# Hybrid encoder block on eight cores: six late weights' low halves are made earlier and stored to DRAM

## The chip, the cores and the metric

The kernel runs on the 8 cores of one Trainium2 chip. Every core runs the same program on its own 2 x 128 token rows; no core waits for another. The metric is the device time of the slowest core in microseconds (us). Engines are named as in the profile: PE (TensorE), DVE (VectorE), ACT (ScalarE), POOL (GpSimd), SP (SyncE, which here only issues DMAs).

## What is computed

One residual block over `x` (2048 tokens x 1024 channels), all in float32:

```python
h = rmsnorm(x, norm_pre_g)
u_c, z_c, q, k, v, z_a, g = split_cols(h @ w_in)
y_c = conv_branch(u_c, z_c, ...)              # GLU, causal depthwise conv of width 31, LayerNorm, SiLU, projection
o   = diff_attention(q, k, v, lam, ...)       # 4 heads, 2 softmax maps each, ALiBi, block-causal mask
y_a = (o * silu(z_a)) @ w_attn_proj
gates = sigmoid(g)                            # two gates per channel
mixed = gates[0] * y_c + gates[1] * y_a
out = x + rmsnorm(mixed @ w_out, norm_post_g)
```

## The kernel before

Each core holds two tiles of 128 tokens for which it computes everything, and computes the keys and values of all 16 tiles of 128 tokens itself. A float32 product is made of three products of rounded operands: every operand `a` is split into `hi` (rounded by ACT to the format that PE multiplies fast) and `lo = a - hi` (DVE, `subtract_high`, L1156), and PE adds hi x hi, lo x hi and hi x lo (`three`, L1721).

The program is written by hand: each engine has one fixed list of steps, and semaphores tie them. PE works through `middle_jobs` and `last_jobs`, each job filling one of eight PSUM banks in turn; a bank is claimed again only when its content has been drained. The order on PE is: input projections and gates (to about 155 us), the keys of tile groups 0 and 1 with the conv branch, `conv_out_rows` (to about 200 us), the values of tiles 4 to 7, then for groups 2 and 3 the transposed norms (`turn_norms(g)`, L1841), the keys by columns (`key_columns(g, h)`, L1833) and the values (`token_rows`, L1721). `turn_norms(g)` on PE needs `rstd` of all tiles below 4(g + 1). For a tile t this comes from SP's `load_rows(t)` (L582), ACT's `measure(t)` (L787, a square with a running sum) and three small POOL operations (`make_rstd`, L1096 to L1104). `rows_late` has two buffers, used in turn. SP's `turn_rstd(g)` takes the transposed norms to DRAM and back as a broadcast, which DVE's `scale_columns` needs.

Then come the eight attention steps s = 0 to 7 (L1940 scores, L1803 transposes, L1960 probabilities times values), one (token tile, head) each: DVE adds the distances and takes the maximum (L1333), ACT makes the exponentials (L1000), DVE subtracts the maps (L1363), PE transposes, ACT copies (`copy_probs`, L1010), PE multiplies. After them `attention_out` (weights: late chunks 0 to 3), DVE's `mix` (L1394, L1397) with the gates and the conv result brought back from DRAM (`load_back`, L715, L717), the transposes of `mixed` and `project_mixed` (weights: late chunks 4 to 11), and the last norm.

The twelve late weight chunks (128 x 1024, 512 KB each) are loaded by SP's `load_late(n)` (L680) during the attention, into places that the keys of a head have left once its scores are made. ACT makes `late_hi` (L1038, order in `LATE_IN_STEP`), DVE `late_lo` (`split_late`). DVE does chunks 4 to 9 only after `copy_attention(0)`, between the steps of the tail. SP issues everything in one queue: a wait in SP's list holds all that stands behind it. SP's list in the middle is: spill of the conv result (L654), x of tile 8, rows 10, x 9, rows 11, x 14, rows 12, x 15, `turn_rstd(2)`, rows 13 to 15, x 12, x 13, `turn_rstd(3)`.

## Time and profile before

| | before |
|---|---|
| median of 3 runs | 410.09 us (409.82 to 410.41) |
| the profiled execution | 411.52 us |
| its span, from the first to the last instruction (core 2, the slowest) | 409.7 us |
| spans of the eight cores | 405.6 to 409.7 us, granted clock 0.997 to 0.999 |
| busy: PE, DVE, ACT, POOL | 397.5, 280.4, 197.1, 57.8 us |
| DMA | 61.98 MB, mean 151 GB/s |

Each row of the profile's page and of the answers drawn from the trace comes from this one execution. A timeline row gives the start, the time taken, the engine, the line of the kernel, what is written and read, how many instructions are merged, and in brackets how long the engine was idle before it and what released it. A row of the view of one tile gives the number of instructions, their shortest, median and longest duration in ns and the first and last start; for a DMA that duration is its issue on SP, and a second row gives the time from issue to landing. A row of the table of windows gives the length of the window, the busy time and instruction count of PE, PEld (weight loads), DVE, ACT and POOL, the granted clock of PE, the busy share of the DMA engines and GB/s.

### The profile page before, as it was taken

The page shows a single profiled execution, that of the slowest core. Times are in us where ns is not written, and L with a number is a line of the kernel's source. Part 1 is how long each engine was busy: PE and PEld are TensorE (multiplying, and loading weights), DVE is VectorE, ACT ScalarE, POOL GpSimd, SP SyncE. Part 2 cuts the span into 40 slices and gives each one's busy share as a digit, 9 for nine tenths or more (in the row PEclk, how much of TensorE's full clock was granted, in tenths as well). Part 3 has the DMA queues.
Part 4 walks back from the last instruction along what each step waited for, and adds up shares of the span by engine and source line. Part 5 has one row for each costly group of instructions (what it writes and reads, how often), then busy time and mean ns, then how long its engine had stood idle before and what let it go on. Part 6 is the DMA issues. An engine that isn't in the chain of part 4 may idle for free.

```text
span 409.7 us, 5517 instructions; the slowest of 8 cores (405.6 to 409.7 us)
## 1 busy us (share of the span) xinstructions
PE 397.5 (97%) x2075; PEld 338.7 (83%) x2075; DVE 280.4 (68%) x466; ACT 197.1 (48%) x298; POOL 57.8 (14%) x93
## 2 busy tenths in 40 slices
PE   7999999999999999999999999999999999999994
PEld 7989988888887888888888888888888878798783
DVE  1866999999979879636423163258548999989342
ACT  3756978718465363256044251122124786865120
POOL 0002204362013000300021020100000121323000
PEclk9999999999999999999999999999999999999999
DMA  7999764835786576100384411120120531665011
GB/s 182 311 342 329 259 222 160 269 124 174 223 304 237 205 260 229 52 2 0 92 297 176 129 53 51 53 61 16 53 77 26 187 97 49 234 188 204 22 53 52
DMA packets 23987, 61.98 MB, mean 151 GB/s; under 512 B 3084, under 2 KB 8472, under 8 KB 23832
## 3 DMA queue, kind: packets, MB, share of 16 engines
q1 hardware_dynamic: 22808, 60.32, 44.3%
q10 hardware_dynamic: 1152, 1.30, 1.4%
q8 instruction: 17, 0.28, 0.3%
q14 instruction: 10, 0.08, 0.1%
HBM read 55.31 MB, written 4.20 MB: 145 GB/s over the span
## 4 chain that ended last, share of the span: by engine, by line
PE 65%; DVE 15%; ACT 7%; DMA 6%; issue 4%; SPq 1%; POOL 0%; DVEq 0%; POOLq 0%; ACTq 0%
PE banks L1721 42%; PE banks L1833 16%; DMA b_raw<-w_early 4%; PE banks L1803 3%; ACT scores L1000 3%; PE banks L1940 2%; DVE w_lo L1156 2%; DVE kv_lo L1190 2%; PE banks L1960 2%; DMA w_raw<-w_early 2%; DVE conv_out L1237 2%; SPq L531 1%; DVE late_lo L1156 1%; DVE scores L1333 1%; ACT probs_t L1010 1%
## 5 line engine op out<-in xcount | busy, mean ns | idle before, releaser
L1721 PE MATMUL banks<-kv_hi,x_parts 128*128 128x512 f32 x320 | 98.7, 389 | 0.0
L1721 PEld LDWEIGHTS banks<-kv_hi,x_parts 128*128 128x128 f32 x320 | 59.9, 188 | 12.3
L1721 PE MATMUL banks<-kv_lo,x_parts 128*128 128x512 f32 x160 | 62.3, 389 | 0.0
L1833 PE MATMUL banks<-x_parts,kv_hi 128*128 128x512 f32 x192 | 59.5, 391 | 0.0
L1156 DVE TENSOR_TENSOR w_lo<-w_raw,w_hi 128x1024 fp32r<-128x1024 f32 x36 | 43.2, 1218 | 9.2 <-ACT w_hi L767 6.9
L1237 DVE SCALAR_TENSOR_TENSOR conv_out<-conv_in,small_all,conv_out 128x256 f32<-128x256 f32 x120 | 49.0, 476 | 0.0
L767 ACT CAST w_hi<-w_raw 128x1024 fp32r<-128x1024 f32 x32 | 33.0, 1046 | 19.1 <-DMA w_raw<-w_early 19.0
L1833 PEld LDWEIGHTS banks<-x_parts,kv_hi 128*128 128x128 f32 x192 | 35.7, 188 | 7.5
L1833 PE MATMUL banks<-x_parts,kv_lo 128*128 128x512 f32 x96 | 37.4, 389 | 0.0
L1721 PEld LDWEIGHTS banks<-kv_lo,x_parts 128*128 128x128 f32 x160 | 30.0, 188 | 6.3
L1000 ACT ACTIVATE scores<-scores,neg_max 128x1024 f32<-128x1024 f32 (+1 forms) x16 | 25.2, 1577 | 16.6 <-DVE neg_max L1342 16.6
L1156 DVE TENSOR_TENSOR x_parts<-x_raw,x_parts 128x1024 fp32r<-128x1024 f32 x16 | 19.3, 1222 | 19.1 <-ACT x_parts L782 19.1
L1721 PE MATMUL banks<-w_hi,own_hi 128*128 128x512 f32 x80 | 31.7, 396 | 0.6 <-DVE w_lo L1156 0.6
L840 ACT CAST keys<-k_rows 64x512 fp32r<-64x512 f32 x24 | 14.9, 619 | 35.2 <-DVE k_rows L1299 34.9
L1721 PE MATMUL banks<-w_hi,own_lo 128*128 128x512 f32 x80 | 31.5, 394 | 0.0
L1721 PE MATMUL banks<-w_lo,own_hi 128*128 128x512 f32 x80 | 31.5, 394 | 0.0
L1249 DVE TENSOR_SCALAR values<-banks,value_scale 128x512 f32<-128x512 f32 x16 | 12.0, 749 | 27.1 <-PE banks L1721 18.8
L782 ACT CAST x_parts<-x_raw 128x1024 fp32r<-128x1024 f32 x16 | 16.8, 1048 | 24.3 <-DMA x_raw<-x_cols 24.1
L1940 PE MATMUL banks<-keys,q_parts 128*128 128x512 f32 x96 | 25.9, 406 | 0.3 <-DVE row_max L1333 0.3
L1308 DVE TENSOR_TENSOR keys<-k_rows,keys 64x512 fp32r<-64x512 f32 x24 | 16.5, 686 | 12.5 <-ACT keys L840 12.2
L1096 POOL TENSOR_SCALAR mean_sq<-ssq 128x1 f32<-128x1 f32 x16 | 10.1, 633 | 101.4 <-ACT rows_late L787 58.6
L1960 PE MATMUL banks<-values,probs_t 128*128 128x128 f32 x192 | 23.1, 275 | 0.0
(181 smaller groups left out, 759.8 us busy)
## 6 DMA issues: line engine op xcount, KB each, us to landing
w_raw<-w_early SPq DMA_DIRECT2D x32, 512.0 KB, 6.3
x_raw<-x_cols SPq DMA_DIRECT2D x16, 512.0 KB, 4.1
late_raw<-w_late SPq DMA_DIRECT2D x12, 512.0 KB, 4.2
kv_raw<-w_early SPq DMA_DIRECT2D x8, 512.0 KB, 13.7
rows_early<-x_rows SPq DMA_DIRECT2D x8, 512.0 KB, 5.9
rows_late<-x_rows SPq DMA_DIRECT2D x8, 512.0 KB, 5.1
w_raw<-w_early SPq DMA_DIRECT2D x8, 256.0 KB, 9.3
b_raw<-w_early SPq DMA_DIRECT2D x4, 512.0 KB, 16.3
```

What stands on the lines that cost most here:

```text
L767: nc.scalar.copy(w_hi[slot][:, :], w_raw[slot][:, :]).then_inc(w_hi_ready, 1)
L782: nc.scalar.copy(x_high(t), x_raw[SLOT[t]][:, :, :]).then_inc(x_hi_ready, 1)
L840: nc.scalar.copy(keys[rows, h, m, group_columns(g)], k_rows[rows, n % 2, :]).then_inc(kt_hi_ready, 1)
L1000: nc.scalar.activation(row, row, ACT.Exp, bias=neg_max[:, s % 2, m:m + 1], scale=slope(step_head(s)), accum_out=row_sum[:, s, m:m + 1]).th ...
L1156: nc.vector.tensor_tensor(out, raw, high.bitcast(F32), ALU.subtract).then_inc(signal, 1)
L1237: nc.vector.scalar_tensor_tensor(out=dst, in0=src, scalar=taps[:, c, tap:tap + 1], in1=dst, op0=ALU.mult, op1=ALU.add).then_inc(conv_step, 1)
L1308: done = nc.vector.tensor_tensor(keys[low, h, m, group_columns(g)], k_rows[high, n % 2, :], keys[high, h, m, group_columns(g)].bitcast(F32 ...
L1721: done = nc.tensor.matmul(out, a, w, start=first and part == 0, stop=last and part == 2)
L1803: done = nc.tensor.transpose(out[:, j * width:(j + 1) * width], source, ident[:, :])
L1833: done = nc.tensor.matmul(out.rearrange("p (a b n) -> p a b n", a=2, b=2), w[:, k, cols], x, start=k == 0 and part == 0, stop=k == KD - 1 ...
L1940: done = nc.tensor.matmul(out[:, half * BANK:(half + 1) * BANK], q_parts[:, s % 2, m, part, :], keys[:, step_head(s), m, block * BANK:(blo ...
L1960: done = nc.tensor.matmul(out[:, 0:P], probs_t[s][:, k, :], values[:, k, step_head(s) * P:(step_head(s) + 1) * P], start=k == 0, stop=k == ...
```

## The change

The low halves of late chunks 4 to 9 (`SPILLED`) are made earlier. During the keys and values of groups 2 and 3, SP loads each of these chunks into a staging place, ACT makes the high half there (`stage_high`), DVE the low half (`stage_low`), and SP stores the low half to the new DRAM tensor `late_low`. The staging places are the parts of `keys` that hold the last key group, so the first writes of that group wait for the last two stores. There are two stages, used in turn. In the attention `load_late(n)` issues a second load for these chunks, of the stored low half, right behind the raw one; ACT makes the high half from the raw one as before, and DVE no longer makes the low half. The raw tile now lies in the place of the high half. PE waits for `late_hi` and for the pair's loads.

```diff
+SPILLED = tuple(range(CHUNKS, CHUNKS + 6))
+OWN_LOW = tuple(n for n in range(LATE_CHUNKS) if n not in SPILLED)
+STAGES = 2
...
+    staged_raw = [in_strips(f"staged_raw{u}", 2 * u) for u in range(STAGES)]
+    staged_lo = [in_strips(f"staged_lo{u}", 2 * u, F32R) for u in range(STAGES)]
+    staged_hi = [in_strips(f"staged_hi{u}", 2 * u + 1, F32R) for u in range(STAGES)]
...
     def wait_late_split(engine, chunk):
-        engine.wait_ge(late_lo_ready, chunk + 1)
+        if chunk in SPILLED:
+            engine.wait_ge(late_hi_ready, chunk + 1)
+            engine.wait_ge(late_lo_loaded[SPILLED.index(chunk) // 2], 32)
+        else:
+            engine.wait_ge(late_lo_ready, OWN_LOW.index(chunk) + 1)
...
+        def load_stage(n):
+            k = SPILLED.index(n)
+            if k >= STAGES:
+                wait_stored(sp, SPILLED[k - STAGES])
+            sp.dma_start(staged_raw[k % STAGES], stage_columns(n)).then_inc(stage_loaded[k % STAGES], 16)
+
+        def store_stage(n):
+            k = SPILLED.index(n)
+            sp.wait_ge(stage_lo_ready, k + 1)
+            sp.dma_start(dram["late_low"][k].rearrange("p (m c) -> p m c", m=MAPS).bitcast(F32),
+                         staged_lo[k % STAGES].bitcast(F32)).then_inc(stage_stored[k % STAGES], 16)
...
         sp.dma_start(dram["conv_spill"], gate_c[:, :, :]).then_inc(conv_spilled, 16)
+        load_stage(4)
+        load_stage(5)
         load_x(8)
         load_rows(10)
         load_x(9)
+        store_stage(4)
         load_rows(11)
         load_x(14)
+        store_stage(5)
+        load_stage(6)
         load_rows(12)
         load_x(15)
+        load_stage(7)
         turn_rstd(2)
-        for t in (13, 14, 15):
-            load_rows(t)
+        store_stage(6)
+        load_rows(13)
+        store_stage(7)
+        load_stage(8)
+        load_rows(14)
+        load_stage(9)
+        load_rows(15)
+        store_stage(8)
+        store_stage(9)
         load_x(12)
...
             sp.dma_start(late_raw[n][:, :], dram["w_late"][n, :, :]).then_inc(late_loaded[n], 16)
+            if n in SPILLED:
+                wait_stored(sp, n)
+                sp.dma_start(late_lo[n][:, :].bitcast(F32), dram["late_low"][SPILLED.index(n)].bitcast(F32))\
+                    .then_inc(late_lo_loaded[SPILLED.index(n) // 2], 16)
...
+        def stage_high(n):
+            k = SPILLED.index(n)
+            act.wait_ge(stage_loaded[k % STAGES], 16 * (k // STAGES + 1))
+            nc.scalar.copy(staged_hi[k % STAGES], staged_raw[k % STAGES]).then_inc(stage_hi_ready, 1)
...
         measure(10)
+        stage_high(4)
         split_x(9)
+        stage_high(5)
         measure(11)
         split_x(14)
         measure(12)
         split_x(15)
+        stage_high(6)
         turn_norms(2)
+        stage_high(7)
         measure(13)
         split_columns(2, 0)
         measure(14)
         split_columns(2, 1)
+        stage_high(8)
         measure(15)
         split_columns(2, 2)
+        stage_high(9)
         split_columns(2, 3)
...
+        def stage_low(n):
+            k = SPILLED.index(n)
+            dve.wait_ge(stage_hi_ready, k + 1)
+            u = k % STAGES
+            subtract_high(staged_lo[u], staged_raw[u], staged_hi[u], stage_lo_ready)
...
         scale_values(5)
+        stage_low(4)
         split_x(9)
+        stage_low(5)
         scale_values(6)
         split_x(14)
         scale_values(7)
         split_x(15)
+        stage_low(6)
+        stage_low(7)
         for h in range(N_HEADS):
             scale_columns(2, h)
             split_columns(2, h)
+            if h == 2:
+                stage_low(8)
+        stage_low(9)
...
         split_attention(0)
-        split_late(4)
-        split_late(5)
         invert_sum(STEPS - 1)
...
         gate_out(STEPS - 2)
-        split_late(6)
-        split_late(7)
         dve.wait_ge(gate_back_loaded[0], 32)
         dve.wait_ge(conv_back_loaded[0], 16)
         mix(0, 0)
         mix(0, 1)
-        split_late(8)
         split_mixed(0)
-        split_late(9)
         split_late(10)
```

In addition `split_columns(3, 0)` on ACT and on DVE waits first for the stores of chunks 8 and 9 (`wait_stored`).

## Rows read from the trace of the kernel before

**Rows 1.** The page: busy time of the engines, share of the span, instructions.

```profile
PE 397.5 (97%) x2075; PEld 338.7 (83%) x2075; DVE 280.4 (68%) x466; ACT 197.1 (48%) x298; POOL 57.8 (14%) x93
```

**Rows 2.** Table of windows, whole core: one of the middle, one of the tail.

```profile
220.00:240.00 20.00, 20.00 (x90) 16.50 (x89) 6.20 (x8) 8.37 (x14) 3.06 (x9) 1.00 0.41 137
...
370.00:380.00 10.00, 9.38 (x62) 8.26 (x60) 8.67 (x11) 4.02 (x8) 3.60 (x3) 1.00 0.52 182
```

**Rows 3.** Timeline of PE in the tail: the last two instructions that waited.

```profile
357.51 1.12 PE L1803 MATMUL banks<-ident,probs 128*128 128x128 f32 x8 [0.39 <-ACT probs_t L1010]
...
372.70 0.66 PE L1803 MATMUL banks<-ident,mixed 128*128 128x128 f32 x4 [0.62 <-DVE mixed L1397]
```

**Rows 4.** Timelines of ACT, POOL and PE: tile 11's measure, its rstd, the transpose.

```profile
216.71 1.06 ACT L787 ACTIVATE rows_late<-rows_late 128x1024 f32<-128x1024 f32 x1 [0.84 <-DMA rows_late<-x_rows]
...
218.22 0.55 POOL L1099 TENSOR_TENSOR rstd<-mean_sq,minus_half 128x1 f32<-128x1 f32 x1
...
222.24 0.27 PE L1841 MATMUL banks<-ident,rstd 128*4 128x128 f32 x1
```

**Rows 5.** Timeline of SP's issues: the spill of the conv result.

```profile
201.66 0.33 SPq L654 DMA_DIRECT2D conv_spill<-gate_c  x1
```

**Rows 6.** View of the tile rows_late: loads of tiles 10, 11, 12.

```profile
L582 SPq DMA_DIRECT2D rows_late<-x_rows x1: 432/432/432, 206.5 to 206.5; - x1
DMA to landing us min/median/max: 5.7/5.7/5.7
...
L582 SPq DMA_DIRECT2D rows_late<-x_rows x1: 690/690/690, 211.9 to 211.9; - x1
...
L582 SPq DMA_DIRECT2D rows_late<-x_rows x1: 432/432/432, 217.4 to 217.4; - x1
DMA to landing us min/median/max: 4.2/4.2/4.2
```

**Rows 7.** Table of windows: two stretches with full DMA engines.

```profile
205.00:210.00 5.00, 5.00 (x24) 4.13 (x22) 0.75 (x1) 1.60 (x4) 2.02 (x6) 1.00 1.02 342
...
365.00:367.00 2.00, 2.00 (x10) 1.69 (x9) 2.00 (x2) 1.16 (x2) 1.59 (x2) 1.00 0.98 246
```

**Rows 8.** View of the tile late_raw: the subtractions of the low halves.

```profile
L1156 DVE TENSOR_TENSOR late_lo<-late_raw,late_hi x12: 1212/1217/1221, 306.8 to 377.2; 128x1024 fp32r<-128x1024 f32 x12
```

**Rows 9.** Timeline of DVE in the tail: chunks 4 and 5, the first mixing.

```profile
362.22 2.35 DVE L1156 TENSOR_TENSOR late_lo<-late_raw,late_hi 128x1024 fp32r<-128x1024 f32 x2
...
369.91 0.69 DVE L1394 TENSOR_TENSOR mixed<-banks,gate_back 128x512 f32<-128x512 f32 x1
```

**Rows 10.** Timeline of ACT: high halves of 6 and 7, copies behind them.

```profile
354.43 1.99 ACT L1038 CAST late_hi<-late_raw 128x1024 fp32r<-128x1024 f32 x2
...
356.78 1.07 ACT L1010 COPY probs_t<-banks 128x512 f32<-128x512 f32 x2
```

**Rows 11.** View of the tile late_raw: issues of chunks 6 and 7.

```profile
L680 SPq DMA_DIRECT2D late_raw<-w_late x2: 333/382/432, 347.4 to 347.8; - x2
DMA to landing us min/median/max: 5.7/6.2/6.6
```

**Rows 12.** View of the tile conv_back: the first of its two loads.

```profile
L717 SPq DMA_DIRECT2D conv_back<-conv_spill x1: 433/433/433, 361.9 to 361.9; - x1
DMA to landing us min/median/max: 5.4/5.4/5.4
```

**Rows 13.** Table of windows at the span's end.

```profile
404.00:406.00 2.00, 0.05 (x1) 0.00 (x0) 1.12 (x3) 0.69 (x2) 0.55 (x1) 1.00 0.00 0
...
408.00:409.70 1.70, 0.00 (x0) 0.00 (x0) 0.00 (x0) 0.00 (x0) 0.00 (x0) 0.65 0.41 155
```

**Rows 14.** Timelines of SP and PE: last spreading of step 5, its scores.

```profile
328.33 2.52 SPq L692 DMA_DIRECT2D q_parts<-q_lo  x4
...
334.46 1.17 PE L1940 MATMUL banks<-keys,q_parts 128*128 128x512 f32 x4
```

More of the change, by code:

```diff
@@ L395, in program, with in_strips @@
     late_lo = [mem.at(f"late_lo{n}", at[1], [P, D_MODEL], F32R) for n, at in enumerate(late_at)]
-    late_raw = [mem.at(f"late_raw{n}", at[1], [P, D_MODEL]) for n, at in enumerate(late_at)]
+    late_raw = [mem.at(f"late_raw{n}", at[0 if n in SPILLED else 1], [P, D_MODEL]) for n, at in enumerate(late_at)]
+    def in_strips(name, head, dtype=F32):
+        strips = mem.at(name, strip[2 * head] + (SEQ - GROUP * P) * 4, [P, 5, BANK], dtype)
+        return strips[:, 0:5:4, :]
+    staged_raw = [in_strips(f"staged_raw{u}", 2 * u) for u in range(STAGES)]
+    staged_lo = [in_strips(f"staged_lo{u}", 2 * u, F32R) for u in range(STAGES)]
+    staged_hi = [in_strips(f"staged_hi{u}", 2 * u + 1, F32R) for u in range(STAGES)]
     attn_hi = mem.at("attn_hi", ro + 16 * KB, [P, OWN, CT, P], F32R)
@@ L454, in program @@
     late_hi_ready, late_lo_ready = sem("late_hi_ready"), sem("late_lo_ready")
+    stage_loaded = [sem(f"stage_loaded{u}") for u in range(STAGES)]
+    stage_stored = [sem(f"stage_stored{u}") for u in range(STAGES)]
+    stage_hi_ready, stage_lo_ready = sem("stage_hi_ready"), sem("stage_lo_ready")
+    late_lo_loaded = [sem(f"late_lo_loaded{u}") for u in range(len(SPILLED) // 2)]
     post_g_loaded, gate_back_loaded = sem("post_g_loaded"), [sem(f"gate_back_loaded{i}") for i in range(OWN)]
@@ L481, in wait_late_split, with stage_columns, wait_stored @@
     def wait_late_split(engine, chunk):
-        engine.wait_ge(late_lo_ready, chunk + 1)
+        if chunk in SPILLED:
[3 more added lines that the diff above has]
+            engine.wait_ge(late_lo_ready, OWN_LOW.index(chunk) + 1)
+    def stage_columns(n):
+        return dram["w_late"][n].rearrange("p (m c) -> p m c", m=MAPS)
+    def wait_stored(engine, n):
+        k = SPILLED.index(n)
+        engine.wait_ge(stage_stored[k % STAGES], 16 * (k // STAGES + 1))
     def wait_used(engine, n):
@@ L837, in split_columns @@
             wait_drained(act, ("kt", g, h))
+            if g == KEY_GROUPS - 1 and h == 0:
+                for late_chunk in SPILLED[-STAGES:]:
+                    wait_stored(act, late_chunk)
             for m in range(MAPS):
@@ L1304, in split_columns @@
             dve.wait_ge(kt_hi_ready, MAPS * (n + 1))
+            if g == KEY_GROUPS - 1 and h == 0:
+                for late_chunk in SPILLED[-STAGES:]:
+                    wait_stored(dve, late_chunk)
             for m in range(MAPS):
@@ L1317, in scale_query @@
             nc.vector.tensor_tensor(rows, rows, cols, ALU.mult).then_inc(q_scaled, 1)
+        def stage_low(n):
+            k = SPILLED.index(n)
+            dve.wait_ge(stage_hi_ready, k + 1)
+            u = k % STAGES
+            subtract_high(staged_lo[u], staged_raw[u], staged_hi[u], stage_lo_ready)
         def split_query():
@@ L2093 @@
     dram["rstd_rows"] = nc.dram_tensor("rstd_rows", (TILES, P), F32, kind="Internal").ap()
+    dram["late_low"] = nc.dram_tensor("late_low", (len(SPILLED), P, D_MODEL), F32R, kind="Internal").ap()
     dram["conv_spill"] = nc.dram_tensor("conv_spill", (P, OWN, D_MODEL), F32, kind="Internal").ap()
```

## The prediction

> **What bounds the kernel now.** I read the page first: TensorE (PE) is busy for 397.5 us of a span of 409.7 us [rows 1]. An engine that is 97% busy is the bound, so an edit on another engine can gain only where PE now waits for it, and it costs as soon as it makes PE wait. The table of windows shows where this is so: between 190 and 300 us PE has no gap at all (220 to 240 us stands for these stretches), while from 370 to 380 us it is idle for 0.62 us [rows 2]. The timeline of PE names the two last gaps: 0.39 us at 357.1 us, where the transposes of the probabilities wait for ScalarE's copy, and 0.62 us at 372.1 us, where the second transpose group of `mixed` waits for VectorE [rows 3]. After 373 us PE runs to its last product without a wait. The execution shown took 411.52 us, 1.8 us more than its span; the median of the three runs is 410.09 us. Differences are worked out on the span and then put on the median.
>
> **What the change takes away.** Six subtractions `late_lo` of 1.22 us each [rows 8], 7.3 us of VectorE, leave the tail. Only those ahead of `mix(0, 0)` can be worth anything: chunks 4 and 5 run at 362.22 us and 6 and 7 end just before the mixing, which starts at 369.91 us [rows 9]. What is late next decides the gain. Without 4 and 5, `subtract_maps(7)` still waits for the exponentials of step 7, so it starts only some 0.5 us earlier; without 6 and 7 the mixing could start at about 367.3 us, unless its transfers are later. `conv_back(0)` lands at 361.93 + 5.4 = 367.3 us now [rows 12]. Either way PE's gap of 0.62 us closes if the mixing starts by 369.3 us, 0.62 us earlier than now. That is the whole gain: 0.62 us, as PE waits for nothing else behind it. Chunks 8 and 9 free VectorE where PE does not wait: nothing.
>
> **What it adds in the middle.** Six loads of 512 KB, six stores, six ScalarE copies of about 1.0 us (two take 1.99 us in [rows 10]) and six subtractions of 1.22 us [rows 8]. VectorE and ScalarE have the room, 6.20 and 8.37 us busy in 20 [rows 2], so their work is free. Their place in the queues is not. The point to watch is `turn_norms(2)` on PE at 222.24 us, which needs `rstd` of tile 11, ready at 218.22 + 0.55 = 218.77 us [rows 4]: a slack of 3.5 us. That `rstd` comes from `measure(11)`, whose rows SP loads with `load_rows(11)`, issued at 211.9 us [rows 6]. The change puts `store_stage(4)` ahead of this load on SP, and the store waits for `stage_low(4)`, which waits for `stage_high(4)`, which stands on ScalarE behind `measure(10)`. So a load that waited only for a free buffer now waits for a chain through three engines:
>
> First, `load_stage(4)` and `(5)` are issued after the spill of 201.66 us [rows 5] and ahead of `load_x(8)` and `load_rows(10)`. The DMA engines are full there: 342 GB/s at a share of 1.02 from 205 to 210 us [rows 7]. Another 2 x 524 KB at 342 GB/s is 3.07 us. The rows of tile 10 now land at 206.5 + 5.7 = 212.2 us [rows 6]; they would land at 215.25 us.
> Second, `measure(10)` holds ScalarE for 1.06 us and its accumulator read, 1.15 us in all (to 216.4 us), `stage_high(4)` ends at 217.45, `stage_low(4)` 1.22 us later at 218.7, and the store takes SP some 0.4 us. `load_rows(11)` goes out at 219.1 us, 7.2 us later than now.
> Third, a row load behind another transfer of 512 KB, with the engines otherwise free, takes 4.2 us (tile 12, issued 0.4 us behind an x tile) [rows 6]: 223.3 us. From the start of `measure(11)` at 216.71 to the ready `rstd` at 218.77 are 2.06 us [rows 4]: 225.4 us.
>
> PE would begin `turn_norms(2)` at 225.4 instead of 222.24 us: a stall of 3.2 us. As PE is the bound and has no later gap that such a shift could fill (its tail waits for engines that themselves wait for PE), it goes to the end in full.
>
> The bounds of this term: if the two extra loads fitted into gaps, tile 10 would land as now, `load_rows(11)` would go out at 216.1 us and `rstd` be ready at 222.4 us, a stall of 0.2 us. Full engines also moved less: 246 GB/s at a share of 0.98 in the tail [rows 7], by which the two loads take 4.26 us; with that and the 5.7 us of tile 10's load [rows 6] in place of 4.2 it is 3.2 + 1.2 + 1.5 = 5.9 us. I take 3.2, since its rate is that of the very stretch.
>
> The trace shows row loads of 4.2 and 5.7 us in this phase [rows 6], the longer one in the fuller queue. The Trainium skill (DMA: Bandwidth & Descriptors, section "Latency and other measured facts") says that the fixed part of a transfer is mostly the round trip to HBM and grows from 0.2 us on average to 2 us at high load. All eight cores get the added traffic at once, so an estimate by that page puts up to 1.8 us more on the load of tile 11: a stall of 5.0 us.
>
> The rest of the middle has cover. `x` of tile 9 is ready about 2.7 us later, near 219.8 us, still ahead of PE's need at 222.5. `turn_rstd(2)` moves from 226.8 to about 231 us behind `stage_high(6)`, and the keys of group 2 with it, but their banks are wanted only eight jobs later, beyond 266 us. Tiles 13 to 15 are measured by about 248 us for a need at 266 us; `load_x(12)` stands behind `store_stage(9)` at about 253 us, its own condition coming at 253.2 us with the shift. The wait for the last two stores ahead of the keys of group 3 comes some 15 us after they have landed. Cost nothing; if that is wrong, another microsecond or two of the same kind.
>
> **What it adds in the tail.** Six more loads of 512 KB and their issues on SP. Chunks 4 and 5 go out ahead of the query spreading of step 5: SP is 0.86 us later, and the last of these small transfers, now issued at about 330.2 us, would land 0.86 + 1.9 us (their median) later, at 333.0 us; PE takes step 5 at 334.46 us [rows 14]. Covered by some 1.4 us; behind a full queue it could be late by one. Chunks 6 and 7 are tighter: raw 7 lands at 347.83 + 6.6 = 354.4 us now [rows 11] and its `late_hi` starts at about 355.4 us, directly ahead of the copy of the probabilities at 356.78 us [rows 10], for which PE already waits at 357.1 us [rows 3]. The low half of 6 now lies ahead of raw 7. Two neighbouring loads landed 1.3 us apart there (353.1 and 354.4 us) [rows 11], so raw 7 lands at 355.7 us: ScalarE waits 0.35 us, and PE with it. With a gap of 2.1 us (246 GB/s [rows 7]) it is 1.2 us; with none, zero. I take 0.35. After that four transfers of chunks 8 and 9 delay `conv_back(0)` by about 1.2 us, to 368.5 us: still before 369.3 us.
>
> **The sum.** 3.2 - 0.62 + 0.35 = +2.9 us. On the median of 410.09 us: 413.0 us.
>
> **Rivals.**
> *The new chain fits into the slack* (18%). The extra loads share the engines without delaying those behind, or the chain is a microsecond shorter at each step. For it: [rows 7] is a mean, and a later transfer need not wait for all that is ahead of it. Against it: even without any delay the chain eats the slack of 3.5 us to the last tenth. From a stall under 1.0 us the tail's gain cancels it: 0.2 - 0.62 = -0.4, so 409.7 us, or up to 410.9 us. This is the case that is not slower; for a gain beyond 0.2% (0.82 us, about what a measurement of this kernel can tell from no change) PE's gap of 0.62 us is too small, unless the gap at 357.1 us closes too.
> *The transfers cost more than at the rate of the row* (15%). The bottleneck becomes DMA, in the middle and again before the copies of 356.78 us: stall 5.0 to 5.9 us, tail +1.2 - 0.62, so 415.7 to 416.6 us.
> *PE's clock falls in the stall* (7%). PE's last product ends at 404.05 us; the granted clock stands at its full level (2.4 GHz) until 408 us and has a mean of 0.65 in the last 1.7 us [rows 13], so in a pause as long as this one it fell to the lower level (1.2 GHz). With a stall near the upper bound the products behind it could run at half speed at first. The 36 filling products of the start take 6.5 us in all, where 0.14 us each, as for the 8 transposes in 1.12 us [rows 3], would be 5.0: a price of 1.5 us at least, on top of a stall of 5.0 and the tail's -0.3: 416.3 us. The Trainium skill (TensorE: Matmul & The Clock Gate, "What's actually happening") states that the engine is throttled by default and that activity releases it; the trace agrees at the span's end.
>
> **Chances.** The forecast's case, a stall of 1.5 to 4.8 us, 411.2 to 414.6 us: 60%. The three rivals: 18, 15 and 7%. Range with at most 2 in 10 outside: 409.8 to 416.6 us. Slower by over 0.2% (above 410.91 us): 0.60 + 0.15 + 0.07 + a little of the first rival's edge = 0.82. Within 0.2%: 0.14. Faster: 0.04.
>
> **What would show it.** In the profile after: a gap of PE of some 3 us directly ahead of the second transpose of line L1841 (`turn_norms(2)`), released by GpSimd's `rstd`; `load_rows(11)` issued 7 us later, with the subtraction of `stage_low(4)` as what SP waited for; no gap at 372 us; the wait for the copy of the probabilities near 357 us (plus the shift) 0.3 us longer. Wrong would be: no gap ahead of `turn_norms(2)`, which would mean that the loads of chunks 4 and 5 did not delay `load_rows(10)`; or a gap elsewhere in the middle, at the keys of group 2 or at tile 12, which I have at nothing.

## The result, and the profile after

The changed kernel takes 1.0328 times the time before (95% interval 1.0312 to 1.0344): its runs took 422.74, 423.71 and 424.98 us, where the kernel before has a median of 410.18 us. That is 13.5 us more. The forecast was 413.0 us, 2.9 us more, with an upper end of 416.6 us. The direction was right; the size was missed by a factor of more than four, and the time lies outside the range. (Executions with one die at a lower clock are left out of every comparison below.)

The profiled execution took 422.74 us. Its slowest core is core 5. First, lines of the page of the kernel after (span, busy times, two of the forty-slice rows, DMA traffic), to be read against [rows 1].

```profile
span 420.9 us, 5562 instructions; the slowest of 8 cores (415.4 to 420.9 us)
...
PE 399.5 (95%) x2075; PEld 340.4 (81%) x2075; DVE 280.5 (67%) x466; ACT 203.1 (48%) x304; POOL 60.1 (14%) x93
...
PE   8999999999999999999983999999999969999994
...
PEclk9999999999999999999996999999999999999999
...
DMA packets 28115, 71.41 MB, mean 170 GB/s; under 512 B 3372, under 2 KB 8760, under 8 KB 27960
```

PE does the same 2075 instructions in 399.5 us instead of 397.5 us, so nearly all of the loss is idle time. The slices show it in two places: a 3 at 221 to 231 us, with the granted clock at 6 tenths in the same slice, and a 6 at 337 to 347 us. DMA moves 9.4 MB more. The list of PE's waits on core 5 (engine, line and what released it; then us in total, number of waits, the longest) puts numbers on the places:

```profile
PE banks L1927 <- POOL rstd L1174: 8.3, 1, 8.3
PE banks L2026 <- issue: 2.9, 1, 2.9
...
PE banks L1889 <- ACT probs_t L1085: 0.8, 2, 0.4
PE banks L1919 <- DVE x_parts L1231: 0.7, 1, 0.7
PE banks L1889 <- DVE mixed L1482: 0.7, 1, 0.7
```

L1927 is `turn_norms(2)` (L1841 before), L2026 the scores of step 5, L1919 the keys of group 3, L1889 the transposes. The first, second and fourth row have no counterpart in the list of the kernel before. On the other cores the wait at `turn_norms(2)` is 4.9 to 9.1 us and that at step 5 is 0.5 to 2.1 us. PE's timeline on core 5 shows each; its first row is the last product before the long wait. It is to be read against [rows 3, 4, 14].

```profile
219.55 0.39 PE L1807 MATMUL banks<-kv_lo,x_parts 128*128 128x512 f32 x1
228.24 0.37 PE L1927 MATMUL banks<-ident,rstd 128*4 128x128 f32 x1 [8.30 <-POOL rstd L1174]
228.45 1.19 PE L1919 MATMUL banks<-x_parts,kv_hi 128*128 128x512 f32 x2
...
232.18 0.63 PE L1919 MATMUL banks<-x_parts,kv_hi 128*128 128x512 f32 x2
...
346.33 1.18 PE L2026 MATMUL banks<-keys,q_parts 128*128 128x512 f32 x4 [2.88 <-issue]
...
384.09 0.66 PE L1889 MATMUL banks<-ident,mixed 128*128 128x128 f32 x4 [0.67 <-DVE mixed L1482]
```

Two things stand here beside the waits. The nine products from 228.45 to 232.18 us take 3.73 us; nine at the pace of the rest of this stage (0.2275 us from one to the next) take 2.05 us. So the pause cost another 1.7 us after it had ended, at the lower level of PE's clock: the granted clock has a mean of 0.50 and 0.81 in these windows (core 5, 5 us each; columns as in [rows 2]):

```profile
215.00:220.00 5.00, 4.94 (x22) 3.75 (x20) 3.36 (x4) 3.75 (x6) 2.18 (x3) 1.00 0.20 82
220.00:225.00 5.00, 0.00 (x0) 0.00 (x0) 2.68 (x3) 0.39 (x1) 0.94 (x1) 1.00 0.71 184
225.00:230.00 5.00, 1.76 (x5) 1.37 (x6) 0.40 (x1) 2.19 (x3) 1.00 (x3) 0.50 1.03 382
230.00:235.00 5.00, 5.00 (x20) 4.03 (x19) 1.49 (x2) 1.35 (x3) 0.19 (x1) 0.81 0.87 263
```

And the gap of 0.62 us at the mixing [rows 3] is still there, 0.67 us long.

What held `rstd`? The same core's issues on SP:

```profile
199.19 0.33 SPq L697 DMA_DIRECT2D conv_spill<-gate_c  x1
199.56 2.54 SPq L631 DMA_DIRECT2D staged_raw<-w_late  x2
...
206.22 0.33 SPq L613 DMA_DIRECT2D rows_late<-x_rows  x1
209.09 0.33 SPq L598 DMA_DIRECT2D x_raw<-x_cols  x1
219.78 0.58 SPq L636 DMA_DIRECT2D late_low<-staged_lo  x1
220.41 0.59 SPq L613 DMA_DIRECT2D rows_late<-x_rows  x1
...
260.82 5.13 SPq L636 DMA_DIRECT2D late_low<-staged_lo  x2
266.00 1.34 SPq L598 DMA_DIRECT2D x_raw<-x_cols  x2
```

From 209.4 to 219.8 us SP issues nothing: it stands at `store_stage(4)`, and `load_rows(11)` goes out behind that store at 220.41 us. Before, on this same core, it went out at 208.12 us. The chain it waited for is in the timelines of ACT and DVE (core 5): the measure of tile 10, the high half, the low half, and last the measure of tile 11, for whose rows ACT waited 5.74 us.

```profile
216.41 1.06 ACT L847 ACTIVATE rows_late<-rows_late 128x1024 f32<-128x1024 f32 x1 [1.25 <-DMA rows_late<-x_rows]
217.46 1.03 ACT L919 CAST staged_hi<-staged_raw 128x1024 fp32r<-128x1024 f32 x1
...
226.13 1.06 ACT L847 ACTIVATE rows_late<-rows_late 128x1024 f32<-128x1024 f32 x1 [5.74 <-DMA rows_late<-x_rows]
```

```profile
218.53 1.23 DVE L1231 TENSOR_TENSOR staged_lo<-staged_raw,staged_hi 128x1024 fp32r<-128x1024 f32 x1 [1.45 <-ACT staged_hi L919]
```

This is the chain of the forecast, link by link. It is only longer.

Which cores are hit hardest shows a pattern that the forecast did not have. Of cores 0 and 1, 2 and 3, 4 and 5, 6 and 7, one issues the spill of the conv result 1.0 to 1.7 us behind the other. The four that come second (0, 3, 5, 7) wait 8.2 to 9.1 us at `turn_norms(2)`, the four that come first 4.9 to 6.6 us. The kernels below that keep the hold and the traffic of the middle show the same in every pair (7.6 to 8.7 against 5.3 to 6.3 us with the middle alone, 7.9 to 9.3 against 5.2 to 7.3 us with x first). Why the second core of a pair fares worse was not tested.

Now the sum. On core 5, whose span grew by 14.9 us (406.0 to 420.9), the terms are: 8.3 (`turn_norms(2)`) + 1.7 (clock) + 2.9 (step 5) + 0.7 (x of group 3) - 0.4 (a wait for the map subtraction, in the list before and not after) + 1.3 (everything up to the spill, at 197.85 us before and 199.19 us after) = 14.5 us. The last term is no effect of the change that I can show: the start phase differs from core to core and run to run by as much.

### The profile page after: what moved, and what is told of

Its sections match the earlier page's. It is cut to its first block, busy times and chain, and to the rows that moved or that the text cites. A ratio compares the mean times of both kernels' runs of the same rounds, so it can differ in the third digit from the quotient of the medians.

```text
span 420.9 us, 5562 instructions; the slowest of 8 cores (415.4 to 420.9 us)
## 1 busy us (share of the span) xinstructions
PE 399.5 (95%) x2075; PEld 340.4 (81%) x2075; DVE 280.5 (67%) x466; ACT 203.1 (48%) x304; POOL 60.1 (14%) x93
## 4 chain that ended last, share of the span: by engine, by line
PE 58%; DMA 15%; DVE 11%; ACT 7%; issue 6%; POOL 1%; SPq 1%; DVEq 0%; POOLq 0%; ACTq 0%
PE banks L1807 36%; PE banks L1919 10%; DMA rows_late<-x_rows 6%; DMA x_raw<-x_cols 3%; PE banks L1836 3%; PE banks L2026 3%; PE banks L1889 2%; DMA conv_back<-conv_spill 2%; DVE kv_lo L1265 2%; PE banks L2046 2%; DMA late_low<-staged_lo 2%; ACT scores L1075 2%; DVE scores L1418 2%; DMA own_all<-own_first 1%; DVE w_lo L1231 1%
## 5 line engine op out<-in xcount | busy, mean ns | idle before, releaser
L1919 PE MATMUL banks<-x_parts,kv_hi 128*128 128x512 f32 x192 | 60.8, 398 | 0.7 <-DVE x_parts L1231 0.7
L1919 PEld LDWEIGHTS banks<-x_parts,kv_hi 128*128 128x128 f32 x192 | 36.5, 192 | 8.7 <-DVE x_parts L1231 1.1
L1919 PE MATMUL banks<-x_parts,kv_lo 128*128 128x512 f32 x96 | 37.9, 395 | 0.0
L904 ACT CAST keys<-k_rows 64x512 fp32r<-64x512 f32 x24 | 14.8, 618 | 34.3 <-DVE k_rows L1374 34.0
L1171 POOL TENSOR_SCALAR mean_sq<-ssq 128x1 f32<-128x1 f32 x16 | 13.4, 838 | 115.4 <-ACT rows_late L847 75.0
L2026 PE MATMUL banks<-keys,q_parts 128*128 128x512 f32 x96 | 25.9, 406 | 3.2 <-issue 2.9
L1387 DVE TENSOR_TENSOR keys<-k_rows,keys 64x512 fp32r<-64x512 f32 x24 | 16.5, 687 | 17.5 <-ACT keys L904 17.2
L842 ACT CAST x_parts<-x_raw 128x1024 fp32r<-128x1024 f32 x16 | 16.8, 1049 | 20.9 <-DMA x_raw<-x_cols 20.8
L1324 DVE TENSOR_SCALAR values<-banks,value_scale 128x512 f32<-128x512 f32 x16 | 11.9, 748 | 21.8 <-PE banks L1807 11.1
L847 ACT ACTIVATE rows_late<-rows_late 128x1024 f32<-128x1024 f32 x8 | 8.5, 1058 | 36.4 <-DMA rows_late<-x_rows 36.4
```

The lines of the kernel that those rows point to most:

```text
L842: nc.scalar.copy(x_high(t), x_raw[SLOT[t]][:, :, :]).then_inc(x_hi_ready, 1)
L904: nc.scalar.copy(keys[rows, h, m, group_columns(g)], k_rows[rows, n % 2, :]).then_inc(kt_hi_ready, 1)
L1171: nc.gpsimd.tensor_scalar(mean_sq[:, t:t + 1], ssq[:, t:t + 1], 1.0 / D_MODEL, EPS, ALU.mult, ALU.add)\
L1387: done = nc.vector.tensor_tensor(keys[low, h, m, group_columns(g)], k_rows[high, n % 2, :], keys[high, h, m, group_columns(g)].bitcast(F32 ...
L1919: done = nc.tensor.matmul(out.rearrange("p (a b n) -> p a b n", a=2, b=2), w[:, k, cols], x, start=k == 0 and part == 0, stop=k == KD - 1 ...
L2026: done = nc.tensor.matmul(out[:, half * BANK:(half + 1) * BANK], q_parts[:, s % 2, m, part, :], keys[:, step_head(s), m, block * BANK:(blo ...
```

## The experiments

Two theories are held against each other. The holds: loads that the middle needs stand on SP behind stores that wait for a chain of engines, and taking the hold away brings the time back. The traffic: the added megabytes delay every transfer behind them, wherever they stand in the queue. Each predicts another time when one part is undone.

### One hold undone: rows of tile 11 ahead of the store

```diff
         load_x(9)
-        store_stage(4)
         load_rows(11)
+        store_stage(4)
```

> The changed kernel with one swap in SP's list: load_rows(11) goes out ahead of store_stage(4), everything else is as changed. Theory A (the stall of 4.9 to 9.1 us ahead of turn_norms(2) comes from the row load that is held behind the wait of the store): load_rows(11) goes out some 11 us earlier, behind x of tile 9 only; what is left is the later landing of x 8, rows 10 and x 9 and the two staging copies ahead of measure(11) on ACT, so a stall of 0.5 to 3 us, PE's clock stays at its full level, and the time falls by 6 to 10 us, to 414 to 418 us. Theory B (the added traffic alone delays the rows, in whatever order): the stall stays at 5 us or more, the time above 420 us.

Measured: ratio 1.0348 (1.0309 to 1.0388), median 424.1 us: no gain over the change as it is, where the theory of the holds had 414 to 418 us. Yet the wait it was aimed at nearly went: 0.2 to 3.1 us on the eight cores instead of 4.9 to 9.1. Another took its place (waits of core 1):

```profile
PE banks L1919 <- DVE x_parts L1231: 5.5, 1, 5.5
```

PE waits at the keys of group 3 for x of tile 12, 2.7 to 6.9 us on all cores. SP on that core says why:

```profile
253.62 5.14 SPq L636 DMA_DIRECT2D late_low<-staged_lo  x2
258.81 1.34 SPq L598 DMA_DIRECT2D x_raw<-x_cols  x2
```

`load_x(12)` stands behind the stores of chunks 8 and 9. In the change as it is, PE arrives 5 to 9 us later and this second hold hardly shows (0.7 us on core 5, at most 1.1 us). The granted clock falls here as well (in the first microsecond behind the wait it is 0.50 on seven cores; on core 4 it is 0.96 there and 0.50 in the next), so the price of the lower clock moved with the wait. The prediction had put this hold at nothing. That theory missed because there are two holds in series.

### The other hold alone, and both

```diff
-        store_stage(8)
-        store_stage(9)
         load_x(12)
         load_x(13)
+        store_stage(8)
+        store_stage(9)
         turn_rstd(3)
```

With this edit and the one above:

> The run with load_rows(11) first kept the changed kernel's time, since PE then waited 2.7 to 6.9 us for x of tiles 12 and 13 at the keys of group 3. Here a second swap is added in SP's list: load_x(12) and load_x(13) go out ahead of store_stage(8) and store_stage(9). Theory A (two row and x loads are each held behind waits of stores, and each alone covers the other): the wait at the keys of group 3 goes, 0.2 to 3 us are left at turn_norms(2) from the traffic, and 0.5 to 3 us at the scores of step 5: 412.5 to 416.5 us. Theory B (the middle's staging work itself, its 6 MB or the copies on ACT and DVE, makes the keys late): 3 us or more of waits at the keys of group 3 stay, 419 us and more.

Measured: 1.0178 (1.0158 to 1.0197), median 417.55 us. The wait at group 3 is gone (0.2 us on one core). `turn_norms(2)` waits 0.2 to 4.8 us and step 5 0.7 to 2.5 us. The time lies 1 us above the 412.5 to 416.5 us expected: more than 3 us are left at `turn_norms(2)` on four cores, and on the slowest, core 7, the copies of the probabilities wait 2.9 us instead of 0.8.

With the edit of `load_x` alone:

> The fourth cell of the square: the changed kernel with load_x(12) and load_x(13) ahead of the last two stores, but load_rows(11) still behind store_stage(4). Theory A (the two holds lie in one chain on SP, so that the first stall pays for the second, and removing the second alone gives back only the 0.2 to 1.1 us that PE still waited there): 422.5 to 424.5 us, the stall of 5 to 9 us at turn_norms(2) as it was. Theory B (independent holds): as much gain as the second hold cost in the run with rows first, 5 us: below 420 us.

Measured: 1.0373 (1.0343 to 1.0404); the wait at `turn_norms(2)` is 5.2 to 9.3 us. So the four corners are 1.0328 (neither), 1.0348 (rows first), 1.0373 (x first) and 1.0178 (both): removing either hold gives nothing, removing both gives 6 us. Each hold hides the other.

### The traffic alone, and the hold alone

To the kernel before only the two loads are added, into the same places and at the same point:

```diff
         sp.dma_start(dram["conv_spill"], gate_c[:, :, :]).then_inc(conv_spilled, 16)
+        for u in range(2):
+            sp.dma_start(staged_raw[u], stage_columns(4 + u)).then_inc(stage_loaded[u], 16)
         load_x(8)
```

> The kernel before with only two loads of 512 KB added (the staging loads of chunks 4 and 5, at their place behind the spill; nobody reads them). It measures what 1 MB in this place costs the transfers behind it. My term said 3.07 us later for rows of tile 10; the profile of the changed kernel has 4.3 to 5.7 us relative to the spill, which holds other things too. Theory A: rows 10 is 3 to 5.5 us later relative to the spill, rows 11 by 1 to 3 us, which the slack of 2.1 to 3.5 us mostly takes: stall 0 to 1 us, time 410 to 411.5 us. Theory B: stall of 3 us and more, time above 413 us.

Measured: 1.0069 (1.0049 to 1.0089), 412.12 to 413.43 us. With no store in SP's way, two loads of 512 KB alone make `turn_norms(2)` wait 0 to 3.0 us, and the time is above the 410 to 411.5 us expected of the theory of the holds: the traffic has a share of its own. On the slowest core:

```profile
PE banks L1851 <- POOL rstd L1106: 3.0, 1, 3.0
```

The other half is a hold without traffic. SP waits for the low half of x of tile 9, and nothing more is moved. `load_rows(11)` then goes out 15.4 to 16.5 us after the spill, where the kernel before has 10.3 us and the change 18.8 to 21.5 us.

```diff
         load_x(9)
+        wait_x(sp, x_lo_ready, 9)
         load_rows(11)
```

> The kernel before with one wait added on SP and no traffic: load_rows(11) waits for the low half of x of tile 9, which is ready 5.2 to 7.8 us after this load's issue in the kernel before. It measures the hold alone, as the run with the two loads measured the traffic alone. By rows of before: the load goes out at 217.1 us instead of 211.9 (core 2), lands 4.2 us later, rstd 2.06 us after that at 223.4, against PE's need at 222.24: a stall of 1.2 us there and of 2 to 3 us on the cores with less slack; 411.3 to 412.7 us. If the rows' landing were late for another reason than their issue, no stall.

Measured: 1.0135 (1.012 to 1.0151), median 415.31 us. The wait was as expected, 0.8 to 2.8 us; the time was not (411.3 to 412.7 expected). The timeline of core 6, the slowest, shows one more cost:

```profile
223.10 0.27 PE L1842 MATMUL banks<-ident,rstd 128*4 128x128 f32 x1 [2.80 <-POOL rstd L1100]
223.32 1.03 PE L1834 MATMUL banks<-x_parts,kv_hi 128*128 128x512 f32 x2
...
227.03 0.62 PE L1834 MATMUL banks<-x_parts,kv_hi 128*128 128x512 f32 x2
```

Nine products from 223.32 to 227.03 us in 3.71 us instead of 2.05: 1.7 us again, after a pause of 2.8 us only. Against core 6 of the kernel before (406.2 us) this core took 6.5 us more, of which 2.8 + 1.7 are these two and 1.3 lies ahead of the stage; the rest, 0.7 us, I can't place.

Hold alone 0.8 to 2.8 us, traffic alone 0 to 3.0 us, together 4.9 to 9.1 us: more than the sum. The delays themselves nearly add up. Counted from the spill, PE needs the `rstd` of tile 11 at 20.6 to 20.8 us on every core of these four kernels. It is ready, as a mean of the eight cores, at 17.5 us before, 22.4 us with the hold alone, 21.8 us with the traffic alone and 27.9 us in the change, that is 4.9, 4.3 and 10.4 us later. The slack of 3.1 us before PE's need (1.6 to 3.8 us, by core) covers part of each delay alone; together they can spend it only once. So both theories hold, each for a part.

### The middle alone and the tail alone

Staging as in the change, but the attention as before (DVE makes all low halves, none is loaded):

```diff
-            if n in SPILLED:
-                wait_stored(sp, n)
-                sp.dma_start(late_lo[n]...)
...
+        split_late(4)
+        split_late(5)
...
+        split_late(6)
+        split_late(7)
```

> The changed kernel with its whole middle (loads, halves, stores) but the attention as before: no second loads, DVE makes the low halves of chunks 4 to 9 itself in the tail. Theory A (the second loads delay the query spreading of step 5, 0.5 to 2.9 us of PE waits, and conv_back, and bring the tail nothing): 1 to 3 us faster than the changed kernel, 421 to 423 us, the same stall of 5 to 9 us ahead of turn_norms(2), no wait of PE at the scores of step 5. Theory B (the tail is neutral or gains its 0.6 us): the same as the changed kernel or slower, 424 us and more.

Measured: 419.51 and 420.66 us (two runs), below the 421 to 423 us expected: 9.4 and 10.5 us of the 13.5. `turn_norms(2)` waits 5.3 to 8.7 us, step 5 not at all, the mixing 0.6 us as before.

The tail alone: no staging; the second loads of chunks 4 to 9 all bring the same stored 512 KB, so the products with these low halves are not the reference's.

> The kernel before with the change of the attention alone: no staging in the middle; chunks 4 to 9 take as low half a second load of 512 KB each, from one DRAM tensor that is written once, at 268 us, so that their products are not the right ones. Same traffic, same semaphores, same relief of DVE as in the changed kernel. Theory A (delay of the spreading by the two extra loads ahead of it; mixing no earlier because conv_back lands later): slower than before by 0.5 to 3 us, 410.7 to 413 us, with a PE wait at the scores of step 5. Theory B (what the prediction had: -0.62 + 0.35): 409.8 us, no such wait.

Measured: 1.0069 (1.0054 to 1.0084), median 412.85 us, so the tail, too, costs 2.7 us, where the forecast had it gain 0.27. On the slowest core:

```profile
PE banks L1944 <- issue: 2.9, 1, 2.9
...
PE banks L1807 <- ACT probs_t L1020: 1.1, 2, 0.7
```

The wait at step 5 is 0.4 to 2.9 us. For the copies of the probabilities PE waits up to 1.8 us (core 2) instead of 0.4, as ACT waits for raw chunk 7. And the mixing does not start earlier by what DVE saves. On core 5 `conv_back` lands 9.1 to 10.7 us after its issue (6.2 to 7.9 us on this core before, 5.4 us for the load in [rows 12]) and DVE waits 2.2 us for it.

Next the queries of step 5 go ahead of chunks 4 and 5 in the same kernel:

```diff
+        spread_query(5)
         load_late(4)
         load_late(5)
-        for s in range(5, STEPS):
+        for s in range(6, STEPS):
             spread_query(s)
```

> The run of the attention's change alone, with one swap in SP's list: the spreading of step 5 goes out ahead of the loads of chunks 4 and 5. Theory A (the 0.4 to 2.9 us wait at the scores of step 5 is the spreading queued behind 2 MB in the same queue): the wait goes, the time falls by 1.5 to 2.9 us against that run's 412.85 us, to 410 to 411.3 us. What then stays above 409.5 us is conv_back and the late loads landing later. Theory B: the wait is from something else, and the time stays at 412.5 us or more.

Measured: 411.64 and 411.25 us (two runs), 1.4 us less than the kernel without this edit. The wait at step 5 is gone; those for the copies (0.8 to 2.5 us) and for the mixing (0 to 0.7 us) stay. That confirms the cause of the wait at step 5: small transfers behind two extra ones of 512 KB.

### What the gain is worth by itself

DVE makes no low halves of chunks 4 to 9 and nothing replaces them; PE takes the high half twice, so the work of PE is the same and those products are not the reference's:

```diff
-            return late_hi[n][:, cols], late_lo[n][:, cols]
+            return late_hi[n][:, cols], (late_hi if 4 <= n < 10 else late_lo)[n][:, cols]
```

> The kernel before without the six subtractions of chunks 4 to 9 and with nothing in their place: PE takes the high half twice, so the products of w_out are not exact. No added transfer anywhere. It measures the whole gain that the change could have. My term: PE's gap of 0.62 us at the transposes of mixed closes and nothing else: 409.5 us, a ratio of 0.9985. Rival (VectorE's tail is worth more, through the attention gate and the split of the attention): 408.5 us or less.

Measured: 0.9975 (0.9966 to 0.9985), nine runs of 408.73 to 409.89 us: 1.0 us, with an interval of 0.6 to 1.4 us. This is all that the change can win, if its transfers cost nothing. PE runs its eight transposes of the mixing in one piece (timeline, core 1), without the gap of [rows 3]:

```profile
370.52 1.04 PE L1800 MATMUL banks<-ident,mixed 128*128 128x128 f32 x8
```

### Can the change be repaired by order alone?

The staging steps are moved back, behind transfers that the middle needs sooner. Chunk 4 is loaded behind rows 11, chunk 5 behind rows 12, the first store stands behind x of 15, and chunks 8 and 9 are loaded behind x of 12 and x of 13. The lists of ACT and DVE follow.

```diff
-        load_stage(4)
-        load_stage(5)
         load_x(8)
         load_rows(10)
         load_x(9)
-        store_stage(4)
         load_rows(11)
+        load_stage(4)
         load_x(14)
-        store_stage(5)
-        load_stage(6)
         load_rows(12)
+        load_stage(5)
         load_x(15)
+        store_stage(4)
...
```

> The changed kernel with the same six staging loads, copies, subtractions and stores, all placed behind the transfers that PE waits for next: chunks 4 and 5 are loaded behind rows 11 and rows 12, 6 and 7 between rows 13 and 15, and 8 and 9 behind x 12 and x 13. The attention is as changed. Theory A (place, not amount): no wait of PE at turn_norms(2) nor at the keys of group 3 (under 0.5 us together), full clock; what stays is the tail's 2.7 us as measured alone: 412.5 to 414 us. Theory B (amount): 3 us and more of waits in the middle, above 416 us.

Measured: 1.0112 (1.0094 to 1.0131), 414.39 to 415.73 us, somewhat above the 412.5 to 414 us expected. The middle is whole again, with all six loads and stores still in it (windows, core 4):

```profile
195.00:245.00 50.00, 50.00 (x223) 41.27 (x222) 17.00 (x21) 19.06 (x28) 7.06 (x21) 1.00 0.70 216
245.00:270.00 25.00, 25.00 (x113) 20.59 (x112) 15.18 (x18) 8.80 (x12) 3.20 (x4) 1.00 0.50 176
...
```

PE is busy 50.00 of 50.00 us and 25.00 of 25.00, at clock 1.00, and no core's list of waits has one for `rstd` or for x. So the 9 to 10 us of the middle were the place of the transfers, not their number. What remains is the tail, with step 5 waiting 1.5 to 4.1 us (0.4 to 2.9 us with the tail alone). With the queries of step 5 first as well:

> The run with the staging placed later, and in addition the spreading of step 5 ahead of the loads of chunks 4 and 5. Theory A (three places of SP's list made the whole loss: rows 11 and x 12 and 13 in the middle, the spreading in the attention): 1.5 to 4 us under that run's 414.9 us, 411 to 412.5 us; what stays above before is the later landing of the raw halves and of conv_back, as in the tail's run with the spreading first (411.4 us). Theory B (the staged traffic costs in the middle even where PE does not wait): 413 us or more.

Measured: 1.0057 (1.004 to 1.0074), 411.09 to 413.18 us, three of the four runs above the 411 to 412.5 us expected. Left are waits for the copies (0.8 to 2.3 us), for the mixing (0.7 to 1.4), at the first product of `project_mixed` (up to 1.3) and for the scores (up to 0.4). Then each low half is loaded only in the order in which PE needs it:

```diff
-        for n in range(6, LATE_CHUNKS - 2):
-            load_late(n)
+        load_late(6)
+        load_late(7)
+        load_low(6)
+        load_late(8)
+        load_late(9)
...
         load_back(0)
+        load_low(7)
...
+        load_low(8)
+        load_low(9)
```

> As the run above, and the loads of the low halves go out only after what is needed before them: 4 and 5 behind the spreading of step 6, 6 behind raw 7, 7 behind load_back(0), 8 and 9 behind raw 10 and 11. The complete function of the change with every transfer in order of need. Theory A (the tail's rest is queueing behind the low halves): ScalarE's wait for raw 7 and the wait for conv_back go, and the gain of the freed DVE shows, which was 1.0 us when measured alone: 409.2 to 410.2 us, at or below before. Theory B (the tail has no bandwidth left for 3 MB more): 411 us or more, as the run above.

Measured: 1.0089 (1.0066 to 1.0112), median 413.99 us: no better than the last, rather worse. The copies are back at 0.8 us, but PE now waits 0.9 to 2.6 us at the first product of `project_mixed` (timelines of PE and ACT, core 6):

```profile
376.00 0.47 PE L1816 MATMUL banks<-late_hi,mixed_hi 128*128 128x512 f32 x1 [2.62 <-issue]
```

```profile
372.41 1.04 ACT L1123 CAST late_hi<-late_raw 128x1024 fp32r<-128x1024 f32 x1 [3.48 <-DMA late_raw<-w_late]
```

ACT waits 3.48 us for raw chunk 10 and with it holds the split of `mixed`. `conv_back` lands 8.7 and 14.0 us after its issue on this core. In each of the three orders of the tail that were run, whatever is put first, something else is late. Here the traffic theory holds: none of the three found room for 3 MB more.

Last a smaller version: only chunks 4 and 5, staged late, their low halves loaded behind the queries of step 6.

```diff
-SPILLED = tuple(range(CHUNKS, CHUNKS + 6))
+SPILLED = tuple(range(CHUNKS, CHUNKS + 2))
```

> The change for chunks 4 and 5 alone: staged behind rows 11 and rows 12, their low halves loaded behind the spreading of step 6, in a stretch with little traffic; chunks 6 to 9 as before. DVE loses the two subtractions ahead of subtract_maps(7). Theory A (the tail has no bandwidth for the low halves of 6 to 9, but the early ones are free): mixing starts 0.5 us earlier, PE's gap of 0.62 us shrinks to about 0.1, 409.6 us; the first version not slower than before. Theory B (even these 3 MB cost somewhere): 411 us or more.

Measured: 1.0008 (0.9999 to 1.0017), eleven runs with a median of 410.15 us: no difference from the kernel before, where 409.6 us was expected. The mixing starts earlier (368.01 us on core 3), but PE still waits 0.67 us between the transposes of its halves: the two halves of `mix` are 1.34 us apart (two operations of 0.69 us), and PE's four transposes of the first take 0.44 us. DVE would have to be further ahead to close this gap, as it is without any low half of 4 to 9 (there the mixing starts 3.5 us before PE's first transpose of it, on core 1; here 1.5 us). No version of the change that was run beats the kernel before.

## Why the prediction was wrong, step by step

- **Which wait.** Right: a gap ahead of `turn_norms(2)`, released by `rstd`, with `load_rows(11)` behind `store_stage(4)` on SP. From the start of tile 10's measure to that issue 4.0 us passed (3.85 in the forecast), from the start of tile 11's measure to the end of its `rstd` 2.1 us (2.06).
- **Rows of tile 10 later by 3.07 us.** The main term that was mis-sized. On core 5, counted from the spill, tile 10's measure begins 5.7 us later than before. Over all cores it begins 10.5 to 12.9 us after the spill before, 14.8 to 15.2 us after the change on the first core of each pair and 16.6 to 17.5 us on the second. For the first cores 3.07 us was near; the time is that of the slowest, and this is a second one. I had taken two loads at 342 GB/s, "the rate of that very stretch". After the change the stretch moves less at first, with the engines nearly full:

```profile
200.00:205.00 5.00, 5.00 (x23) 4.14 (x23) 0.00 (x0) 0.00 (x0) 0.00 (x0) 1.00 0.89 203
205.00:210.00 5.00, 5.00 (x23) 4.14 (x23) 0.75 (x1) 2.19 (x4) 2.01 (x6) 1.00 1.02 336
210.00:215.00 5.00, 5.00 (x23) 4.13 (x22) 0.00 (x0) 0.89 (x1) 0.00 (x0) 1.00 1.01 326
```

  The first of these windows has 203 GB/s at a share of 0.89, and at that rate the two loads are 5.2 us; the next two move 336 and 326 GB/s, so this sum is an estimate of the delay and not its cause. The slower row that I had for a full queue (246 GB/s, [rows 7]) was used for the bound and not for the value, and by it, too, the loads take less (4.26 us) than the 5.7 us that were lost.
- **Landing of tile 11's rows 4.2 us.** It took 5.7 us, 1.5 more: the value of the bound. The Trainium skill (DMA: Bandwidth & Descriptors, "Latency and other measured facts") puts HBM's access latency at 0.2 us on average and 2 us at high load; the estimate from it, up to 1.8 us more, was nearer to this than the 4.2 us without any addition. No run here separates that latency from the wait behind other transfers.
- **Slack 3.5 us.** That was core 2 of one execution. Core 5 had 2.8 us in the same execution, and the cores range from 1.6 to 3.8 us. Together, on core 5: 3.2 + 2.6 (traffic) + 1.5 (landing) + 0.7 (slack) = 8.0 of the 8.3 us.
- **The clock.** A rival at 7%, with "1.5 us at least" on top. It came true, at 1.7 us, on top of a stall larger than that rival had, and on all eight cores (granted clock 0.50 behind the wait). That the price came near is luck: it was read from the 36 filling products at the start, and there the granted clock is 1.00 (core 2 before, 0 to 8 us), so these rows show no price of the lower clock. The Trainium skill (TensorE: Matmul & The Clock Gate, "What's actually happening") says that activity releases the throttle; the trace agrees, as PE took the nine products from 228.45 to 232.18 us at the lower level and went on at the full one.
- **"The rest of the middle costs nothing."** Wrong for `load_x(12)` behind `store_stage(9)`. It cost 0.7 us on core 5 only because the first stall hid it, and 2.7 to 6.9 us as soon as that was removed. I had put its issue at about 253 us, and had not compared it with PE's need. On core 5 the low half of x of tile 13 ends at 256.9 us before, and PE needs it at 262.1 us: a slack of 5.2 us. With rows 11 ahead of the store, `load_x(12)` goes out 14.0 us later than before on this core (259.94 against 245.96 us), as `stage_low(9)` on DVE runs only behind the keys of group 2.
- **Spreading of step 5 "covered by some 1.4 us".** Wrong: 0.5 to 2.9 us of wait. Only the 0.86 us of SP's issues were counted, and the small transfers were given their unloaded 1.9 us; behind 2 MB they took 4.0 to 6.7 us on core 5.
- **The gain of 0.62 us.** The relief alone is worth 1.0 us, with 0.62 us just inside the interval. In the change none of it comes: `conv_back` lands 9.2 to 9.4 us after its issue on core 5, not the 5.4 + 1.2 of the forecast, and DVE waits for it where it used to subtract:

```profile
381.29 0.69 DVE L1479 TENSOR_TENSOR mixed<-banks,gate_back 128x512 f32<-128x512 f32 x1 [2.27 <-DMA conv_back<-conv_spill]
```

- **Raw chunk 7 later by 0.35 us.** Not seen on core 5 (PE waits 0.8 us in all for the copies, as before). On core 2 of the kernel with the tail alone the longest of these waits is 1.8 us instead of 0.4, so 1.4 us more, a little beyond the bounds of 0 to 1.2 us.

The mechanism was right, then, and the step that failed is the sizing of its main term, 3.2 us where 4.9 to 9.1 us were measured; its sum also left out four things that the runs show: the clock (1.7 us), the wait at step 5 (0.5 to 2.9 us), the second hold, and a `conv_back` too late for the gain. The common fault is that every DMA price was read from a stretch without the added traffic, while each of the eight cores adds 9.4 MB at the same time. What stays open is 0.7 us of core 6 in the kernel with the hold alone, why the second core of a pair is later, and why pauses of nearly the same length end with the clock at different levels (below).

## What to carry to other kernels

Before a wait goes into the list of an engine that issues loads, list everything behind it. Compare each new issue time with what the consumer needs, not with the old issue. Do it for every such place, as a first stall hides the second, and one repaired alone shows no gain. Add up delays, not waits, and take the slack off once. Price added traffic by the slowest rate at which full engines ran in the trace, use the landing times of loaded stretches for everything behind it, and look at all cores, as the slowest one sets the time. A saving of DVE time is worth only the gap that PE has (here 1.0 us). Trading it for 9.4 MB of DMA on all cores needs room in two places of the schedule; in the tail no order that was run had it.

## What the runs showed of the hardware

The clock fell in shorter pauses than the forecast had reckoned with (a stall of 5.0 us), and the length of the pause did not decide it. In the kernel with the hold alone it fell with a pause of 2.8 us on core 6 (the windows below, 2.5 us each, have a granted clock of 0.70 and 0.62) and of 2.3 us on core 0, while core 5 of the same execution went on at the full level after 2.4 us. In the kernel with the two loads alone core 3 went on at the full level after 2.95 us. On core 6 the fall came when PE was at work again: it resumed at 223.10 us, and the granted clock is 1.00 from 223.0 to 223.5 us and 0.50 from 223.5 to 224.0 us. The falls on core 5 after the change and on these two cores cost 1.7 us each, within the first nine to eleven products.

```profile
222.50:225.00 2.50, 1.90 (x6) 1.42 (x7) 1.59 (x2) 2.16 (x4) 0.95 (x3) 0.70 0.69 280
225.00:227.50 2.50, 2.50 (x9) 2.01 (x7) 1.52 (x2) 1.06 (x2) 0.87 (x3) 0.62 0.00 1
```

The busy share of the DMA engines is no measure of the rate: a share of 0.89 went with 203 GB/s and one of 1.03 with 382 GB/s in the same kernel. The time from issue to landing of a 512 KB load ran from 4.2 us in [rows 6] to 10.2 us for the rows of tile 10 and 12.0 us for the slower of the first two staged chunks (core 5 after the change).

In each pair of cores a load takes longer on the core that comes second. In the kernel with the hold alone `load_rows(11)` goes out at nearly the same time after the spill on all cores (15.4 to 16.5 us). ScalarE takes its rows 4.8 to 5.2 us after the issue on the four second cores (0, 3, 5, 6) and 3.2 to 3.6 us after it on the four first ones (1, 2, 4, 7). PE waits 2.0 to 2.8 us on the former and 0.8 to 1.3 us on the latter.

A wait of the engine that issues the loads held a load behind it by some 11 us, while the DMA engines stood at a share of 0.20 (core 5, 215 to 220 us).
